# Half of the weight splits of two projection stages moved from VectorE to GpSimd, and five waits and copies moved within their queues

### What does this kernel compute?

```python
mod = silu(c) @ ada_w + ada_b
sh_a, sc_a, g_a, sh_f, sc_f, g_f = jnp.split(mod, 6, axis=-1)
h = rms_norm(x, attn_pre_norm) * (1 + sc_a) + sh_a
proj = h @ w_in                       # q and kv latents, rope key, heads of differential attention
o_mla, o_diff = attention(rms_norm(q_lat) @ w_uq, rms_norm(kv_lat) @ w_ukv, dq, dk, dv, bias)
y = jnp.concatenate([o_mla, o_diff], -1) @ w_o
x = x + g_a * rms_norm(y, attn_post_norm)
h = rms_norm(x, ffn_pre_norm) * (1 + sc_f) + sh_f
u = conv3(h @ w_up, conv_w) + conv_b
x = x + g_f * rms_norm((gelu(gate) * val) @ w_down, ffn_post_norm)

proj = rms_norm(x, norm_g) @ w_in_2   # 47 tiles of 128 columns: B heads, compressed and windowed A heads, gates
o_b = banded_attention(rope(qb), rope(kb), vb, 128, sink)
o_a = g0 * o_compressed + g1 * o_selected + g2 * o_window
x = x + jnp.concatenate([o_a * silu(za), o_b * silu(zb)], -1) @ w_out
return rms_norm(x, final_g)
```

### What does the change do?

The low parts of 15 halves of pass B and of 16 halves of the mixer's output projection, every second one, are made by GpSimd in place of VectorE, with a semaphore of their own. Besides, five things change place: the token sums of the mixer's output follow their unit by one step, not two; ScalarE makes tiles 8 to 11 of h behind the last eviction of pass A, not ahead of it; the rotation of the B key comes after unit 1 of the second input projection, not after unit 2, and its swap after unit 2, not 4; the wait for the transposed compressed probabilities stands at unit 45, not 46; and the high and low parts of the B heads are made later in the queues of ScalarE and VectorE.

```diff
--- before.py
+++ after.py
@@ -135,6 +135,20 @@
 
 
 BANK, BANK_BEFORE, EVAC_COUNT = make_banks()
+
+
+POOL_HALVES = set(range(N_IN + 1, 2 * N_IN, 2)) | set(range(H_O, H_FF, 2))
+
+
+def make_lo_counts():
+    out, n = [], {True: 0, False: 0}
+    for h in range(N_HALVES):
+        n[h in POOL_HALVES] += 1
+        out.append(n[h in POOL_HALVES])
+    return out
+
+
+LO_COUNT = make_lo_counts()
 
 
 SC_A, SH_A, G_A, SC_F, SH_F, G_F = range(6)
@@ -333,7 +347,7 @@
 
         raw_loaded = [sem(f"raw_loaded{i}") for i in range(RAW_SLOTS)]
         inputs_loaded = [sem(f"inputs_loaded{i}") for i in range(7)]
-        hi_split, lo_dve = sem("hi_split"), sem("lo_dve")
+        hi_split, lo_dve, lo_pool = sem("hi_split"), sem("lo_dve"), sem("lo_pool")
         gemm_step, unit_evac = sem("gemm_step"), sem("unit_evac")
         ada_used, mod_summed, mod_ready = sem("ada_used"), sem("mod_summed"), sem("mod_ready")
         silu_c = sem("silu_c")
@@ -490,7 +504,7 @@
 
         def lo_done(h):
 
-            return lo_dve, h + 1
+            return (lo_pool if h in POOL_HALVES else lo_dve), LO_COUNT[h]
 
         def squares_in(slot):
 
@@ -893,10 +907,8 @@
                     mod_sum(5, j - 11, 4)
             for j in range(KT):
                 unit(U_O_B + j, range(HEADS), h_hi, h_lo, (out_free, HEADS, HEADS) if j == 0 else None)
-                if j >= 2:
-                    token_sums("y1", j - 2)
-                if j == KT - 1:
-                    token_sums("y1", KT - 2)
+                if j:
+                    token_sums("y1", j - 1)
                 if 11 <= j < 15:
                     mod_sum(6, j - 11, 4)
             token_sums("y1", KT - 1)
@@ -1032,10 +1044,10 @@
                     pe.wait_ge(tok_copied, 15)
                 if CMP_AFTER <= j < CMP_AFTER + 8:
                     compress(j - CMP_AFTER)
-                if j == 2:
+                if j == 1:
                     pe.wait_ge(unit_evac, before)
                     rotate(3, 5, proj2, KB, "swap32", 1)
-                elif j == 4:
+                elif j == 2:
                     pe.wait_ge(roped, 4)
                     nc.tensor.matmul(ps[:, OUT, 0:S], con("swap64"), proj2[:, KB, :], start=True, stop=True
                                      ).then_inc(swap_ready, 1)
@@ -1091,12 +1103,12 @@
                     compress_scores()
                 if B_STEP <= j < B_STEP + 19:
                     step(b_maps, j - B_STEP)
-                if j == N_IN2 - 1:
-                    pe.wait_ge(cmp_T_copied, 2)
                 if j >= A_STEP:
                     step(a_maps, j - A_STEP)
                 if j in (44, 45):
                     compress_turn(j - 44)
+                    if j == 45:
+                        pe.wait_ge(cmp_T_copied, 2)
 
             for j in range(KT):
                 unit(U2["b", j], range(HEADS, KT), h_hi, h_lo, (b_lo, 0, HEADS) if j == 0 else None)
@@ -1264,15 +1276,13 @@
             hi(2)
             hi(3)
             for j in range(N_IN):
-                if j == N_IN - 1:
-                    act.wait_ge(mod_ready, 4)
-                    h_high("x0", SH_A, range(SLAB, SLAB + 4))
                 evac(U_IN + j, proj1[:, IN_TILES[j], :])
                 hi(H_IN + j + 4)
                 if j == 12:
                     act.wait_ge(angle_ready, 1)
                     nc.scalar.activation(cs1[:, :, :], cs1[:, :, :], ACT.Sin).then_inc(cs_ready, 1)
-            h_high("x0", SH_A, range(SLAB + 4, KT))
+            act.wait_ge(mod_ready, 4)
+            h_high("x0", SH_A, range(SLAB, KT))
             def sub_squares(a):
                 if a == 0:
                     act.wait_ge(lat_lo, 1)
@@ -1458,7 +1468,7 @@
 
             for j in range(N_IN2):
                 u = U2["in", j]
-                if 0 < j < N_IN2 - 1:
+                if j:
                     ahead(u, 0)
                 if j == N_IN2 - 1:
                     act.wait_ge(gemm_step, half_step(half_of(u)))
@@ -1466,7 +1476,6 @@
                         act.wait_ge(o_raw, 4 * b + 4)
                         nc.scalar.activation(h_hi[:, HEADS + 4 * b:HEADS + 4 * b + 4, :],
                                              proj2[:, QB + 4 * b:QB + 4 * b + 4, :], ACT.Copy).then_inc(b_hi, 1)
-                    ahead(u, 0)
                 if j:
                     ahead(u, 1)
                 if CMP_AFTER <= j < CMP_AFTER + 8:
@@ -1476,7 +1485,7 @@
                     silu_z(j // 17, ZB + j - 13, u)
                 elif j in (42, 46):
                     silu_z(2 + j // 46, ZA + j - 42, u)
-                if j == 5:
+                if j == 3:
 
                     act.wait_ge(swap_ready, 1)
                     nc.scalar.activation(proj2[0:64, KB + 1, :], ps[0:64, OUT, 0:S], ACT.Copy, scale=-1.0
@@ -1536,6 +1545,8 @@
 
             def lo(h):
 
+                if h in POOL_HALVES:
+                    return
                 dve.wait_ge(hi_split, h + 1)
                 V.tensor_tensor(w_lo[:, h % W_SLOTS, :], raw[:, raw_slot("w", h), :],
                                 w_hi[:, h % W_SLOTS, :].bitcast(F32), ALU.subtract).then_inc(lo_dve, 1)
@@ -1836,10 +1847,8 @@
             for i in range(item, 64):
                 ada(i)
             lo(H_IN_B)
-            lo(H_IN_B + 1)
             modulate("x0", lambda k: scale_cols[:, 0, k:k + 1], SH_A, SLAB, KT, 4, 3, 4)
             lo(H_IN_B + 2)
-            lo(H_IN_B + 3)
             def normal_latents(tiles, stage, scale):
 
                 dve.wait_ge(wide_ready, TOKEN[stage] + 1)
@@ -2066,18 +2075,8 @@
             def rope2(at, bank, tile, d, n=2):
                 rope(at, bank, rope_part.rearrange("p a b -> p (a b)"), proj2, tile, n, con(f"cos{d}"), con(f"sin{d}"))
 
-            def b_low():
-
-                for b in range(2):
-                    dve.wait_ge(b_hi, b + 1)
-                    tiles = slice(HEADS + 4 * b, HEADS + 4 * b + 4)
-                    V.tensor_tensor(h_lo[:, tiles, :], proj2[:, QB + 4 * b:QB + 4 * b + 4, :],
-                                    h_hi[:, tiles, :].bitcast(F32), ALU.subtract).then_inc(b_lo, 4)
-
             for j in range(N_IN2):
                 u = U2["in", j]
-                if j == N_IN2 - 1:
-                    b_low()
                 if j:
                     ahead(u, 0)
                 dve.wait_ge(gemm_step, unit_step(u))
@@ -2120,6 +2119,12 @@
                 a = j - B_STEP
                 if 3 <= a < len(b_maps) + 3 and b_maps[a - 3]["last"]:
                     take_b(b_maps[a - 3])
+            for b in range(2):
+                dve.wait_ge(b_hi, b + 1)
+                tiles = slice(HEADS + 4 * b, HEADS + 4 * b + 4)
+                V.tensor_tensor(h_lo[:, tiles, :], proj2[:, QB + 4 * b:QB + 4 * b + 4, :], h_hi[:, tiles, :].bitcast(F32),
+                                ALU.subtract).then_inc(b_lo, 4)
+
             def add_out(u, j):
                 dve.wait_ge(gemm_step, unit_step(u))
                 V.tensor_tensor(x[:, j, :], ps[:, BANK[u], 0:S], x[:, j, :], ALU.add).then_inc(unit_evac, 1)
@@ -2155,6 +2160,12 @@
             nc.gpsimd.memset(dk_second[0:64, :, :], 0.0).then_inc(pad_zero, 1)
             nc.gpsimd.memset(kr_second[0:64, :], 0.0).then_inc(pad_zero, 1)
 
+            def lo(h):
+
+                pool.wait_ge(hi_split, h + 1)
+                nc.gpsimd.tensor_tensor(w_lo[:, h % W_SLOTS, :], raw[:, raw_slot("w", h), :],
+                                        w_hi[:, h % W_SLOTS, :].bitcast(F32), ALU.subtract).then_inc(lo_pool, 1)
+
             def second_half(n, keys, second):
 
                 nc.gpsimd.tensor_copy(second, keys).then_inc(pad_moved, 1)
@@ -2163,11 +2174,20 @@
                 pool.wait_ge(pad_ready, n + 1)
 
             pool.wait_ge(pad_zero, 2)
-            for h in range(HEADS):
-                pool.wait_ge(unit_evac, U_IN_B + 9 + 3 * h)
-                second_half(h, proj1[64:128, DK + h, :], dk_second[64:128, h, :])
+            made = 0
+            for j in range(-4, N_IN):
+                if j >= 9 and j % 3 == 0:
+                    h = (j - 9) // 3
+                    pool.wait_ge(lo_pool, made)
+                    pool.wait_ge(unit_evac, U_IN_B + 9 + 3 * h)
+                    second_half(h, proj1[64:128, DK + h, :], dk_second[64:128, h, :])
+                if H_IN_B + j + 4 in POOL_HALVES and j + 4 < N_IN:
+                    lo(H_IN_B + j + 4)
+                    made += 1
             pool.wait_ge(roped, 1)
             second_half(HEADS, kr_first[64:128, 0, :], kr_second[64:128, :])
+            for h in range(H_O, H_FF, 2):
+                lo(h)
             pool.wait_ge(x_ready, XN["y1"] + KT)
             nc.gpsimd.memset(y[:, :, :], 0.0).then_inc(y_zero, 1)
```

### Where does the old version spend its time?

One profiled execution on the slowest core, in us unless ns is written; L12 is line 12 of the kernel. 1 busy time (PEld: TensorE's weight loads), 2 busy tenths in 40 slices (PEclk: granted clock), 3 DMA queues, 4 the chain that ended last, 5 costly groups with the idle time before them and its releaser, 6 DMA issues.

```text
span 1798.3 us, 33902 instructions
## 1 busy us (share of the span) xinstructions
PE 1740.6 (97%) x14152; PEld 1697.8 (94%) x14152; DVE 1259.1 (70%) x1848; ACT 893.1 (50%) x1445; POOL 17.8 (1%) x31
## 2 busy tenths in 40 slices
PE   4999999999899999999999999999899999999997
PEld 3899999999889999999999999999899999999997
DVE  7898998787587667667667756656665575655653
ACT  8554445554465445445445445435634544446553
POOL 0000000000000000000000000000000000000000
PEclk9799999999999999999999999999999999999999
DMA  9799788688537666666667655655355444764331
GB/s 378 295 408 351 264 290 278 231 286 314 208 126 238 209 202 231 207 199 227 217 197 228 220 180 183 186 168 174 106 155 165 149 129 131 234 200 121 115 118 48
DMA packets 102967, 376.10 MB, mean 209 GB/s; under 512 B 11552, under 2 KB 11936, under 8 KB 102688
## 3 DMA queue, kind: packets, MB, share of 16 engines
q1 hardware_dynamic: 102816, 373.95, 62.1%
HBM read 371.80 MB, written 2.10 MB: 208 GB/s over the span
## 4 chain that ended last, share of the span: by engine, by line
PE 88%; DVE 5%; ACT 4%; issue 2%; DMA 0%; DVEq 0%; SPq 0%; ACTq 0%
PE ps L574 25%; PE ps L575 25%; PE ps L576 25%; PE ps L696 3%; DVE ada_acc L1555 2%; ACT masks L1233 1%; PE ps L730 1%; PE ps L629 1%; PE ps L607 1%; DVE w_lo L1540 1%; ACT w_hi L1120 1%; PE ps L715 1%; PE ps L738 1%; PE ps L615 1%; PE ps L680 1%
## 5 line engine op out<-in xcount | busy, mean ns | idle before, releaser
L574 PE MATMUL ps<-h_hi,w_hi 128*128 128x256 f32 x3248 | 940.7, 290 | 8.1 <-DVE h_lo L1658 4.3
L575 PE MATMUL ps<-h_lo,w_hi 128*128 128x256 f32 x3248 | 921.2, 284 | 0.0
L576 PE MATMUL ps<-h_hi,w_lo 128*128 128x256 f32 x3248 | 921.0, 284 | 0.0
L1540 DVE TENSOR_TENSOR w_lo<-raw,w_hi 128x1024 fp32r<-128x1024 f32 x510 | 623.9, 1224 | 272.4 <-ACT w_hi L1120 268.4
L1120 ACT ACTIVATE w_hi<-raw 128x1024 fp32r<-128x1024 f32 x510 | 538.1, 1057 | 479.4 <-PE ps L576 455.3
L574 PEld LDWEIGHTS ps<-h_hi,w_hi 128*128 128x128 f32 x3248 | 625.3, 193 | 16.1 <-issue 10.1
L575 PEld LDWEIGHTS ps<-h_lo,w_hi 128*128 128x128 f32 x3248 | 625.6, 193 | 1.4
L576 PEld LDWEIGHTS ps<-h_hi,w_lo 128*128 128x128 f32 x3248 | 625.2, 192 | 0.0
L1555 DVE SCALAR_TENSOR_TENSOR ada_acc<-raw,c_act,ada_acc 128x1024 f32<-128x1024 f32 x180 | 228.1, 1280 | 4.4 <-DMA raw<-in_ada 0.5
L574 PE MATMUL ps<-g_hi,w_hi 128*128 128x256 f32 x704 | 200.8, 285 | 0.6 <-DVE conv L1944 0.6
L576 PE MATMUL ps<-g_hi,w_lo 128*128 128x256 f32 x704 | 199.2, 283 | 0.0
(11 more groups left out here) (228 smaller groups left out, 1272.1 us busy)
## 6 DMA issues: line engine op xcount, KB each, us to landing
raw<-in_weights SPq DMA_DIRECT2D x510, 512.0 KB, 4.0
raw<-in_ada SPq DMA_DIRECT2D x192, 512.0 KB, 4.9
x<-in_x SPq DMA_DIRECT2D x1, 2048.0 KB, 13.4
out_y<-x SPq DMA_DIRECT2D x3, 512.0 KB, 2.9
consts<-in_consts SPq DMA_DIRECT2D x1, 798.0 KB, 8.4
out_y<-x SPq DMA_DIRECT2D x2, 256.0 KB, 3.1
params<-in_params SPq DMA_DIRECT2D x1, 504.0 KB, 6.9
probs<-in_pos_q SPq DMA_DIRECT2D x1, 128.0 KB, 2.0
```

Source lines behind the costliest of these rows:

```text
L574: nc.tensor.matmul(out, wh, hi[:, k, :], start=start, stop=False)
L575: nc.tensor.matmul(out, wh, lo[:, k, :], start=False, stop=False)
L576: last = nc.tensor.matmul(out, wl, hi[:, k, :], start=False, stop=stop)
L1540: V.tensor_tensor(w_lo[:, h % W_SLOTS, :], raw[:, raw_slot("w", h), :], w_hi[:, h % W_SLOTS, :].bitcast(F32), ALU.subtract).then_inc(lo_dv ...
```

### What were the times without the change?

| what | before |
|---|---|
| median of 3 runs (range) | 1800.12 us (1799.6 to 1800.63) |
| profiled execution, its own time | 1800.12 us |
| its span | 1798.3 us |
| TensorE matmul busy | 1740.6 us, 97% |
| VectorE busy | 1259.1 us, 70% |
| ScalarE busy | 893.1 us, 50% |
| GpSimd busy | 17.8 us, 1% |
| chain that ended last | TensorE 88%, VectorE 5%, ScalarE 4% |
| `w_lo`, one half on VectorE | 1.22 us, 510 times |
| `w_hi`, one half on ScalarE | 1.06 us, 510 times |
| GpSimd copy of 64x256 | 0.40 us |
| granted TensorE clock, mean | 0.985 of full |

### What happened to the run time?

Slower: a run takes 0.94% more time than it did.

The changed kernel takes 1816.67 us (four runs, 1814.79 to 1817.72) against 1799.86 us before (1798.08 to 1800.63): a ratio of 1.0094, 95% interval 1.0077 to 1.0111. That is 16.8 us slower. The forecast was 1808.0 us, 7.9 us above the 1800.12 us that was known then, and 1816.67 us lies above its range.

The account below looks back on a forecast made before the run. TensorE was taken to bound the kernel, busy 1740.6 of 1798.3 us; waits of +1.6, +2.7, +1.3 and +3.0 us sum to +8.6 us, with at most 1 us back from VectorE's relief: 1808.0 us, range 1803.5 to 1815.

Parts of the forecast that it names:

- VectorE relieved of 31 splits: 31 splits of 1.22 us go to GpSimd; TensorE hardly waits for VectorE in those stages, so at most 1 us gained.
- GpSimd in time for the ring: GpSimd's subtract for a moved split takes an estimated 2 to 4 us; the ring of four slots leaves about 7 us.
- ScalarE's four tiles behind pass A: Pass A to pass B: TensorE has four more tiles to do at ScalarE's pace of 0.42 us a tile, +1.6 us.
- Token sums a step earlier: Token sums of the mixer's output, shifted one step earlier: claimed to cost nothing.
- The rotation of the B key after unit 1: Second input projection: TensorE, done at 1310.4 us, waits for an eviction done at 1313.2 us, +2.7 us.
- Transposes and B heads: Wait right behind the compressed probabilities' transposes, +1.3 us; B heads' low part behind the last unit's eviction, +3.0 us.

### Why was the prediction wrong?

The direction was right; the size was half of what was measured. The main cause of the slowdown is the moves, which cost 11.7 us with every split on VectorE, 5.7 us of it the rotation with its wait and the halved clock behind it; the second is GpSimd's reading of SBUF beside VectorE, 5.6 us by itself. The prediction had 8.6 us for the moves, and at most 1 us of gain for the second. So the larger part of the miss is the second: a gain of up to 1 us was forecast where 5.6 us were lost, and the moves were short by 3.1 us, about what the rotation cost above its wait.

**VectorE relieved of 31 splits: wrong.** The prediction took these splits as leaving VectorE, and asked only whether GpSimd would finish them in time. It did not ask what else VectorE can do meanwhile. With nothing but the splits moved the kernel took 5.6 us more. In the changed kernel VectorE lost 37.8 us of splits and stayed busy for 1259.5 us, against 1259.1. A modulation sum of 1.28 us, with its operands in SBUF, took 3.06 us beside a subtract of GpSimd, and an eviction with one operand in PSUM kept its 0.42 us beside the same subtract. With 31 unused subtracts of 128x896 added on GpSimd, which nobody waits for, the kernel took 29.6 us more; twice as many fills, which read nothing, cost nothing (ratio 1.0000). So a VectorE instruction with two operands in SBUF and a GpSimd instruction that reads SBUF exclude each other, for whole instructions. The Trainium skill, "SBUF — State Buffer", section "Who interferes with whom", says this: a VectorE instruction with two inputs in SBUF contends with a GpSimd instruction that reads SBUF, not with one that only writes. The runs here agree on both halves. Instructions with two inputs are not the only ones that stood: VectorE's scalings of one tile, 0.35 us alone, took up to 2.47 us beside a subtract. TensorE feels it where it waits for VectorE: with nothing but the splits moved, its waits for evictions of `proj` rose from 0.4 to 2.8 us and those for low parts of h from 3.6 to 5.4.

**GpSimd in time for the ring: right.** The subtract took 2.35 us at the shortest and 2.70 in the mean; the estimate was 2 to 4. No wait of TensorE in the changed kernel names a split made by GpSimd.

**ScalarE's four tiles behind pass A, forecast +1.6 us: the wait mis-sized.** With this move and that of the token sums alone TensorE lost 3.2 us there. The forecast let ScalarE's pace of 0.42 us a tile set the stream. It missed that the last four tiles of the scaled h are written by VectorE in turn with the low parts, so that a tile comes every 0.79 us, four of them in 3.2 us, and in the changed kernel a subtract on GpSimd held the first low part for another 1.7 us.

**Token sums a step earlier, forecast free: wrong in the wait.** VectorE evicts these units late, since it has modulation sums to do in between, and TensorE now comes to the squares too early. With the same two moves alone it lost 3.9 us from unit 2 to unit 11 of the last mixer pass, of which the trace names 1.6 us as waits for the squares; what makes the rest was not settled. But TensorE had waited 3.5 us for a modulation sum behind unit 11, and that wait, with a stretch of low clock behind it, vanished. The two moves together cost 2.5 us (ratio 1.0011, 1.0002 to 1.0021) and not the 7.1 us that TensorE had lost by then: in this stage VectorE's sums set the time, and lateness of TensorE ahead of them is largely free. That part of the forecast's reasoning, that each microsecond of a new wait is a microsecond of time as TensorE is 97% busy, fails here.

**The rotation of the B key after unit 1, forecast +2.7 us: the wait right, the price wrong.** The wait measured 2.81 us, and the move alone cost 5.7 us. In the trace of that kernel the rest is the clock: behind the wait it was granted at 0.50, 1.2 GHz, and 15 matmuls started in 4 us, against 35 at full clock, which cost 3.0 us. Ahead of the wait TensorE had stood still four times between 1280 and 1296 us, 4.3 us in all, and was then busy for 9.86 of the 10 us from 1300 to 1310. The Trainium skill, "TensorE: Matmul & The Clock Gate", part 1, gives 1.2 GHz for an idle TensorE and 2.4 GHz for a busy one, and the trace agrees: 0.50 behind the wait, 1.00 some 8 us later. How much the clock takes differs from one execution to the next. In the profiled one of the changed kernel the mean was 0.64 for only 4 us behind the wait, and a stretch of 0.83 that the kernel before has from 1290 to 1300 us was missing, so that TensorE lost 2.9 us over the two places.

**Transposes and B heads, forecast +1.3 and +3.0 us: right.** The waits measured 1.31 and 3.30 us, and in the changed kernel's trace TensorE falls back by 4.9 us over the two. The moves in all cost 11.7 us; less 2.5 and 5.7 us for those timed by themselves, 3.5 us are left for these two. They were not timed alone.

In sum, 5.6 us for GpSimd's splits and 11.7 us for the moves make 17.3, against 16.8 measured.

### What carries over to other kernels?

Before work goes from VectorE to GpSimd, look at what VectorE does meanwhile: if its instructions read two operands from SBUF or scale a tile there, and GpSimd's also read SBUF, the work isn't shared but queued. The test is VectorE's busy time on the page, which must fall by what was taken away. A wait put into TensorE's queue should be priced with the clock that may follow it, and a wait ahead of a stage that another engine sets may cost nothing: look for the next wait that it will shrink.

### What did the runs show of the hardware?

- Beside a subtract of GpSimd, VectorE's sums took up to 3.4 us instead of 1.28, and beside a sum of VectorE's GpSimd's subtract took 3.03 instead of 2.35: who starts later waits.
- VectorE's instructions with one operand in PSUM (0.42 us) were not touched by a subtract, and those with two in SBUF (1.23 us) not by a fill.
- VectorE's scalings of one tile in SBUF by a column (0.35 us) took up to 2.47 us beside a subtract, and up to 0.64 us beside a fill.
- A wait of 2.81 us of TensorE was followed by a granted clock of 0.50 in the next 4 us and 0.70 in the 4 us behind, which cost as much as the wait itself. In another kernel's execution, behind the same wait, the mean was 0.64 for 4 us and 1.00 after that.
